# The last three expert rows in quarters, and the gates by feature halves

## The chip, the cores and the metric

The program runs on all eight NeuronCores of one Trainium2 chip, the same program on each, with no traffic between the cores. Each core computes the output of its own 64 tokens. A core has five engines with queues of their own: PE (matrix products), DVE and ACT (elementwise work), POOL (here almost only the issuer of indirect DMAs) and SP (the issuer of plain DMAs). The metric is device time in microseconds (us) of the slowest core. Before the change it was 373.31 us, the median of three runs (373.25 to 374.0).

## What is computed

```python
def peer_ffn(xn, w_q, subkeys, u_tab, v_tab):        # one block of 128 tokens
    qh = (xb @ w_q).reshape(PEER_BLOCK, PEER_HEADS, 2, PEER_DK // 2)
    sc = jnp.einsum('thpd,hpnd->thpn', qh, subkeys)
    ...                                              # top 16 of each half, top 16 of the pairs -> top, e
    gate = jax.nn.softmax(top, axis=-1)
    act = jnp.einsum('thkd,td->thk', u_tab[e], xb)
    hid = gate * jax.nn.gelu(act, approximate=False)
    return jnp.einsum('thk,thkd->td', hid, v_tab[e])

h = h + jnp.concatenate([o_gla, o_att], axis=-1) @ w_out[i]
h = h + peer_ffn(rms_norm(h, norm_ffn[i]), peer_wq[i], peer_subkeys[i], peer_u[i], peer_v[i])
gate = jax.nn.sigmoid(rms_norm(h, norm_ple[i]) @ w_ple_gate[i])
h = h + (p[i] @ w_ple[i]) * gate
return rms_norm(h, final_norm)
```

A linear attention and a band attention stand ahead of this. Each token then picks 8 x 16 = 128 experts out of 16384. An expert is a row of 1024 numbers u, with which the token's vector is multiplied, and a row of 1024 numbers v, which is added to the token with the weight gate x gelu(u . x). What follows the experts is short: a norm, a 1024 x 1024 gate matrix, a sigmoid, the embedding, a last norm.

## The kernel before, in words

A core has 64 tokens and two groups of four heads, so the 128 partitions hold 64 tokens x 2 head groups, and one step handles one expert for each of the 128 partitions: 64 steps in all (PAIRS = 64, in four rounds of 16). I call what a step fetches **a row**: 128 partitions x 2048 numbers, u in the first 1024, v in the second 1024, 1 MB in all. Six row buffers form a ring (RING = 6). Rows are counted from 0, so the last three are 61, 62 and 63, in buffers 1, 2 and 3.

A row passes four engines:

- POOL issues its indirect DMA (line 487) once row j - 6 has been added (the wait on `s_val`, line 485).
- DVE multiplies u by the token's vector and sums up (`weigh`, line 1404), ACT takes the gelu of the sum (line 1022), DVE makes from it a 128 x 128 diagonal matrix (line 1409, four buffers).
- PE multiplies the diagonal with v, in two feature halves of 512, and accumulates into `acc[0]` and `acc[1]`, PSUM banks 6 and 7 (line 784). Each of these f32 products appears in the records as two passes, so a whole row is four passes.

The last two rows (PARTED = 2) are fetched in parts: the u halves of 62 and 63, then the v halves (lines 490 to 497). POOL reaches these lines only after the ring waits of *all* rows, the last of which wants row 57 added. The indices of the parts stand in `last_parts`, made by DVE in the last round.

What stands behind the rows:

- ACT copies `acc[0]` to H (line 1037), DVE copies `acc[1]` (line 1455).
- PE transposes each half (line 799, four small transposes a half), ACT rounds the transposed half to the high part of `X2` (line 1041), DVE makes its low part (line 1458). `s_x2l` 5 and 6 say that the first and the second half are ready.
- ACT computes the norm of H meanwhile (lines 977 and 979) and loads the sigmoid's table (line 1046).
- PE multiplies `X2` with the gate matrix: four units g0 to g3 of 256 columns, each with eight feature blocks d of two products (high and low weights, lines 527 and 528), 64 products in all. ACT scales a finished unit (line 863), PE folds it back to feature-major form (`fold_t`, line 538), ACT takes the sigmoid (line 1052), DVE adds and squares (lines 1466 to 1471).

Each engine executes in the order in which its code is written; there is no planner. The order on PE and the semaphores decide what runs when.

## Time and profile before

| what | value |
|---|---|
| median of three runs | 373.31 us (373.25 to 374.0) |
| the profiled execution's own time | 374.25 us |
| its span on the slowest core (core 7) | 372.4 us |
| spans of the eight cores | 366.8 to 372.4 us |
| busy on the slowest core | PE 82%, DVE 66%, ACT 34%, POOL 26% |
| bytes moved | 106.60 MB, mean 286 GB/s |
| row additions on PE (line 784) | 130.6 us busy, 256 passes |
| `weigh` on DVE (line 1404) | 78.3 us busy, 64 of 1223 ns |

A span runs from a core's first to its last instruction; the execution's own time also holds what lies around it, here 1.85 us. Busy shares are means over stages with different limits. The change concerns only the last 30 us of the span, so the timeline of that stretch says more than the shares do. All clock times below are counted from the start of the span of the core named.

### The profile page before, as it was taken

Reading aid. Unit: us, or ns where it says so; the run is one execution under the profiler, and the core shown is the slowest. Engines: PE = TensorE matmul, PEld = TensorE weight load, DVE = VectorE, ACT = ScalarE, POOL = GpSimd, SP = SyncE. Lnnn points to the kernel's source line nnn. Section 1 sums busy time; section 2 is a strip of 40 time slices with the busy share of each in tenths; the row PEclk is TensorE's granted clock in tenths of the full one; section 3 lists DMA queues with packets and bytes.
Section 4 is the critical chain, followed back from the end, with each engine's and each line's share of the span. In section 5 each row is a group of like instructions: output and inputs, shape, how many; then the busy total and the mean of one; then the engine's idle time right before and its main releaser. Section 6 shows DMA issues by size and latency. Waiting matters only on the chain.

```text
span 372.4 us, 4368 instructions; the slowest of 8 cores (366.8 to 372.4 us)
## 1 busy us (share of the span) xinstructions
PE 305.4 (82%) x1472; PEld 207.2 (56%) x1472; DVE 245.0 (66%) x684; ACT 125.2 (34%) x244; POOL 96.4 (26%) x104
## 2 busy tenths in 40 slices
PE   4999999997999999966668896577986696666795
PEld 3788899977899998822223562233642232222284
DVE  1762299899565739457885538875868866886615
ACT  3674187626534434201120010313011204440063
POOL 3420008400000003333333333333234333334004
PEclk9999999999899999999898999989998989999998
DMA  7999759829981989999999999999999999999500
GB/s 179 302 335 324 219 195 327 286 86 296 328 297 63 373 259 330 341 331 336 338 335 332 344 323 320 340 341 331 333 333 334 333 334 333 335 331 324 216 2 28
DMA packets 17973, 106.60 MB, mean 286 GB/s; under 512 B 2464, under 2 KB 3616, under 8 KB 6688
## 3 DMA queue, kind: packets, MB, share of 16 engines
q0 software_dynamic: 9504, 67.11, 53.2%
q1 hardware_dynamic: 8448, 39.21, 32.3%
q8 instruction: 12, 0.20, 0.3%
...
## 4 chain that ended last, share of the span: by engine, by line
PE 41%; DMA 35%; DVE 16%; ACT 4%; issue 3%; POOL 1%; SPq 0%; DVEq 0%; POOLq 0%; ACTq 0%
DMA expert_row<-uv,expert 30%; PE bank L555 10%; PE bank L784 7%; DVE expert_row L1404 6%; PE bank L628 4%; DMA x_rows_again<-x 3%; PE bank L527 2%; DVE diag L1409 2%; PE bank L528 2%; PE bank L639 2%; DMA gains_t<-gains_t 2%; PE bank L538 2%; PE bank L515 1%; DVE hit L1382 1%; PE bank L516 1%
## 5 line engine op out<-in xcount | busy, mean ns | idle before, releaser
L784 PE MATMUL bank<-expert_row,diag 128*128 128x512 f32 x256 | 130.6, 643 | 52.5 <-DVE diag L1409 52.2
L784 PEld LDWEIGHTS bank<-expert_row,diag 128*128 128x128 f32 x256 | 46.9, 200 | 127.4 <-issue 125.9
L1404 DVE SCALAR_TENSOR_TENSOR expert_row<-expert_row,xf 128x1024 f32<-128x1024 f32 x64 | 78.3, 1223 | 35.9 <-DMA expert_row<-uv,expert 35.7
L487 POOL DMA_INDIRECT expert_row<-uv,expert x62 | 66.1, 1066 | 137.0 <-PE bank L784 119.8
L1022 ACT ACTIVATE gelu<-acts 128x1 f32<-128x1 f32 x64 | 13.0, 203 | 155.7 <-DVE expert_row L1404 155.6
L1409 DVE TENSOR_SCALAR diag<-dup,gelu,gate 128x128 f32<-128x128 f32 x64 | 26.5, 414 | 23.7 <-ACT gelu L1022 23.0
L1077 DVE TENSOR_TENSOR w_low<-w_raw,w_high 128x2048 fp32r<-128x2048 f32 x13 | 30.1, 2314 | 4.3 <-ACT w_high L845 4.3
L845 ACT ACTIVATE w_high<-w_raw 128x2048 fp32r<-128x2048 f32 x13 | 24.6, 1907 | 2.2 <-PE bank L628 2.2
L736 PEld LDWEIGHTS bank<-h_gained_t,w_raw 128*128 128x128 f32 x192 | 22.9, 192 | 3.8 <-issue 3.8
L736 PE MATMUL bank<-h_gained_t,w_raw 128*128 128x64 f32 x192 | 22.6, 272 | 0.0
L527 PE MATMUL bank<-w_high,own_split 128*128 128x256 f32 x88 | 22.2, 290 | 0.3 <-DVE w_low L1077 0.2
L528 PE MATMUL bank<-w_low,own_split 128*128 128x256 f32 x88 | 21.5, 281 | 0.0
L628 PE MATMUL bank<-gla_scores_t,x_rows_again 128*128 128x256 f32 x64 | 17.0, 416 | 2.5 <-DMA x_rows_again<-x 2.5
L515 PE MATMUL bank<-w_high,xg_t_high 128*128 128x256 f32 x64 | 18.3, 287 | 0.0
L516 PE MATMUL bank<-w_low,xg_t_high 128*128 128x256 f32 x64 | 18.1, 283 | 0.0
L517 PE MATMUL bank<-w_high,xg_t_low 128*128 128x256 f32 x64 | 18.1, 283 | 0.0
L527 PEld LDWEIGHTS bank<-w_high,own_split 128*128 128x128 f32 x88 | 16.6, 188 | 1.1 <-DVE w_low L1077 0.7
L465 POOL TENSOR_SCALAR bias<-valid,bias_far 128x320 f32<-128x320 f32 x4 | 8.2, 2059 | 33.2 <-DMA bias<-bias_near 33.2
L528 PEld LDWEIGHTS bank<-w_low,own_split 128*128 128x128 f32 x88 | 16.6, 189 | 0.0
L555 PE MATMUL bank<-xg_t_high,first_high 128*128 128x512 f32 x48 | 13.6, 423 | 3.5 <-ACT first_high L877 3.5
L471 POOL COPY x_own_t<-x_own_t_in 128x512 f32<-128x512 f32 x1 | 0.6, 608 | 61.0 <-PE bank L528 61.0
L1100 DVE TENSOR_TENSOR first_low<-x_t_first_weights,first_high 128x768 fp32r<-128x768 f32 x8 | 7.6, 955 | 11.6 <-ACT first_high L877 11.6
...
## 6 DMA issues: line engine op xcount, KB each, us to landing
...
```

What stands on the lines that cost most here:

```text
L487: nc.gpsimd.indirect_dma_start(row[j % RING][:], None, ins["uv"], bass.IndirectOffsetOnAxis(ap=expert[:, j:j + 1], axis=0)).then_inc(s_row ...
L515: mm(o, XH[:, d, tok[t]], wh[s][:, d, :], start=(d == 0), stop=False)
L527: mm(o, split[:, d, :], wh[n][:, d, :], start=(opens and d == which[0]), stop=False)
L528: last = mm(o, split[:, d, :], wl[n][:, d, :], start=False, stop=(ends and d == which[-1]))
L555: last = mm(ps.at(name)[:], (FH if u_high else FL)[:, u, d, col], x[:, d, :], start=(d == 0 and made is s_hi0), stop=(d == ND - 1 and made ...
L628: last = mm(ps.at(("ax", d))[:, 0:UC], XA[t][:, d * P:(d + 1) * P], AT[:, :, t * CHUNK:(t + 1) * CHUNK], start=(t == 0), stop=(t == NT - 1))
L736: last = mm(ps.at(name)[:, side * CHUNK:(side + 1) * CHUNK], raw[n][:, d, side * DK:(side + 1) * DK], HT[:, d, :], start=(d == 0), stop=(d ...
L784: last = mm(acc[half][:], diag[j % DIAGS][:], row[j % RING][:, D + half * SEQ:D + (half + 1) * SEQ], start=False, stop=(j == PAIRS - 1))
L845: A(wh[n][:], raw[n][:], ACT.Copy).then_inc(s_hi, 1)
L1077: V_.tensor_tensor(wl[n][:], raw[n][:], wh[n][:].bitcast(F32), ALU.subtract).then_inc(s_lo, 1)
L1404: V_.scalar_tensor_tensor(out=u, in0=u, scalar=1.0, in1=XF[:], op0=ALU.mult, op1=ALU.mult, accum_out=acts[:, j:j + 1]).then_inc(s_dot, 1)
L1409: V_.tensor_scalar(diag[j % DIAGS][:], dup[:], gel[:, j:j + 1], gate[:, j:j + 1], ALU.mult, ALU.mult)\
```

## The change

Four things change:

1. PARTED is 3. Row 61 is no longer fetched whole; it comes in parts like 62 and 63.
2. There are three parts: the u half (1024 numbers), the first v quarter row (512 numbers, the first feature half of v) and the second. POOL issues u of 61, 62, 63, then first v halves of 61, 62, 63, then second v halves: nine indirect DMAs, each with its own semaphore, where there were one whole row and four parts.
3. PE adds the first feature halves of 61, 62 and 63, then the second half of 61, then does the first four transposes, then adds the second halves of 62 and 63. On DVE the low part of the first half stands ahead of the copy of `acc[1]`.
4. The gates take the first feature half (d 0 to 3) in g0 to g3, then the second half. The second four transposes stand behind g0's first half.

```diff
@@ -80,7 +80,7 @@
 
 RING, DIAGS, H_ROW, UNIT_ROW = 6, 4, 3, 4
 
-PARTED = 2
+PARTED = 3
 
 PSUM_RING = 6
 
@@ -265,7 +265,7 @@
     cv, cr, ce = own("cand_values", [P, NCAND]), own("cand_rest", [P, NCAND]), own("cand_experts", [P, NCAND])
     best, nbest = own("best", [P, ROUNDS, TOPK]), own("neg_best", [P, ROUNDS])
     pos, posf, exf = own("pos", [P, TOPK], U32), own("pos_f", [P, TOPK]), own("expert_f", [P, TOPK])
-    expert, last_parts = own("expert", [P, PAIRS], U32), own("last_expert_parts", [P, 2 * PARTED], U32)
+    expert, last_parts = own("expert", [P, PAIRS], U32), own("last_expert_parts", [P, 3 * PARTED], U32)
     gate, gsum, ginv = own("gate", [P, PAIRS]), own("gate_sum", [P, ROUNDS]), own("gate_inv", [P, ROUNDS])
     acts, gel = own("acts", [P, PAIRS]), own("gelu", [P, PAIRS])
 
@@ -311,7 +311,8 @@
     s_best, s_gexp, s_gate, s_idx, s_sel = sem("best_found"), sem("gate_exp_made"), sem("gate_steps"), \
         sem("experts_found"), sem("select_steps")
     s_row = [sem(f"expert_row_in{j}") for j in range(RING)]
-    s_last_u, s_last_idx = [sem(f"last_expert_u_in{k}") for k in range(PARTED)], sem("last_expert_parts_found")
+    s_last_u, s_last_v0, s_last_v1 = [[sem(f"last_expert_{part}_in{k}") for k in range(PARTED)] for part in ("u", "v0", "v1")]
+    s_last_idx = sem("last_expert_parts_found")
     s_dot, s_gelu, s_diag, s_val = sem("acts_made"), sem("gelu_made"), sem("diag_made"), sem("rows_added")
     s_acc_a, s_acc_d, s_ht = sem("experts_added_act"), sem("experts_added_dve"), sem("h_transposed")
     s_gm, s_hf, s_hs, s_hg = sem("ple_gated"), sem("h_final"), sem("h_final_squared"), \
@@ -487,14 +488,15 @@
                     nc.gpsimd.indirect_dma_start(row[j % RING][:], None, ins["uv"], bass.IndirectOffsetOnAxis(
                         ap=expert[:, j:j + 1], axis=0)).then_inc(s_row[j % RING], 16)
 
-            pool.wait_ge(s_last_idx, 2)
-            for part in range(2):
+            pool.wait_ge(s_last_idx, 3)
+            for part in range(3):
                 for k in range(PARTED):
-                    j = PAIRS - PARTED + k
+                    j, w = PAIRS - PARTED + k, D if part == 0 else SEQ
+                    first = 0 if part == 0 else D + (part - 1) * SEQ
                     nc.gpsimd.indirect_dma_start(
-                        row[j % RING][:, part * D:(part + 1) * D], None, ins["uv"].rearrange("e (h d) -> (e h) d", h=2),
+                        row[j % RING][:, first:first + w], None, ins["uv"].rearrange("e (h d) -> (e h) d", d=w),
                         bass.IndirectOffsetOnAxis(ap=last_parts[:, part * PARTED + k:part * PARTED + k + 1], axis=0))\
-                        .then_inc(s_row[j % RING] if part else s_last_u[k], 16)
+                        .then_inc((s_last_u, s_last_v0, s_last_v1)[part][k], 16)
 
             for d in range(ND):
                 if d % 2 == 0:
@@ -774,17 +776,22 @@
             embed()
             for side in range(2):
                 query(1, 1, side)
+            def add_row(j, half):
+
+                return mm(acc[half][:], diag[j % DIAGS][:], row[j % RING][:, D + half * SEQ:D + (half + 1) * SEQ],
+                          start=False, stop=(j == PAIRS - 1))
+
             for r in range(ROUNDS):
                 for i in range(TOPK):
 
                     j = r * TOPK + i
+                    if j >= PAIRS - PARTED:
+                        break
                     pe.wait_ge(s_row[j % RING], 16 * (j // RING + 1))
                     pe.wait_ge(s_diag, j + 1)
                     for half in range(2):
-                        last = mm(acc[half][:], diag[j % DIAGS][:], row[j % RING][:, D + half * SEQ:D + (half + 1) * SEQ],
-                                  start=False, stop=(j == PAIRS - 1))
-                        if half or j == PAIRS - 1:
-                            last.then_inc(s_val, 1)
+                        last = add_row(j, half)
+                    last.then_inc(s_val, 1)
 
                     if r + 1 < ROUNDS:
                         if r and i < 4:
@@ -793,12 +800,26 @@
                             key_scores(r + 1)
 
 
-            for g in range(2):
+            def last_half(half, k):
+                pe.wait_ge((s_last_v0, s_last_v1)[half][k], 16)
+                pe.wait_ge(s_diag, PAIRS - PARTED + k + 1)
+                return add_row(PAIRS - PARTED + k, half)
+
+            def transposed(g):
                 pe.wait_ge(s_acc_d if g else s_acc_a, 1)
                 for d in range(4):
                     last = nc.tensor.transpose(acc[g][:, d * CHUNK:(d + 1) * CHUNK],
                                                H[0:CHUNK, (4 * g + d) * P:(4 * g + d + 1) * P], ident[0:CHUNK, 0:CHUNK])
                 last.then_inc(s_ht, 1)
+
+            for k in range(PARTED):
+                last = last_half(0, k)
+            last.then_inc(s_val, 1)
+            last_half(1, 0)
+            transposed(0)
+            for k in range(1, PARTED):
+                last = last_half(1, k)
+            last.then_inc(s_val, 1)
 
             def squares(k):
                 if k == 0:
@@ -813,18 +834,18 @@
                 fold_t(f"g{k}_t", 11 + k).then_inc(*ps.made(f"g{k}_t"))
 
             pe.wait_ge(s_x2l, 5)
-            halves("g0", U_GATE, X2, range(ND // 2), ends=False)
+            for k in range(4):
+                halves(f"g{k}", U_GATE + k, X2, range(ND // 2), ends=False)
+                if k == 0:
+                    transposed(1)
             pe.wait_ge(s_x2l, 6)
-            halves("g0", U_GATE, X2, range(ND // 2, ND), opens=False)
-            halves("g1", U_GATE + 1, X2)
-            halves("g2", U_GATE + 2, X2)
-            halves("g3", U_GATE + 3, X2, range(2), ends=False)
+            for k in range(3):
+                halves(f"g{k}", U_GATE + k, X2, range(ND // 2, ND), opens=False)
             fold_gate(0)
-            halves("g3", U_GATE + 3, X2, range(2, 4), opens=False, ends=False)
+            halves("g3", U_GATE + 3, X2, range(ND // 2, ND - 1), opens=False, ends=False)
             fold_gate(1)
-            halves("g3", U_GATE + 3, X2, range(4, 7), opens=False, ends=False)
+            halves("g3", U_GATE + 3, X2, range(ND - 1, ND), opens=False)
             fold_gate(2)
-            halves("g3", U_GATE + 3, X2, range(7, 8), opens=False)
             fold_gate(3)
             for k in range(4):
                 squares(k)
@@ -1033,7 +1054,7 @@
                                 high_gate(n, half)
 
 
-            act.wait_ge(s_val, PAIRS)
+            act.wait_ge(s_val, PAIRS - PARTED + 1)
             A(H[:, 0:SEQ], acc[0][:], ACT.Copy).then_inc(s_acc_a, 1)
 
             for g in range(2):
@@ -1439,9 +1460,9 @@
                             found(r + 1, FOUND, TOPK)
                             if r + 1 == ROUNDS - 1:
 
-                                for part in range(2):
+                                for part, (n, first) in enumerate(((2.0, 0.0), (4.0, 2.0), (4.0, 3.0))):
                                     V_.tensor_scalar(last_parts[:, part * PARTED:(part + 1) * PARTED],
-                                                     exf[:, TOPK - PARTED:TOPK], 2.0, float(part), ALU.mult, ALU.add)\
+                                                     exf[:, TOPK - PARTED:TOPK], n, first, ALU.mult, ALU.add)\
                                         .then_inc(s_last_idx, 1)
                         elif i == 12:
                             gates(r + 1)
@@ -1451,12 +1472,15 @@
                                 low_gate(n, half)
 
 
-            dve.wait_ge(s_val, PAIRS + 1)
-            V_.tensor_copy(H[:, SEQ:D], acc[1][:]).then_inc(s_acc_d, 1)
-            for g in range(2):
+            def h_low(g):
                 dve.wait_ge(s_x2h, 4 + g + 1)
                 V_.tensor_tensor(X2[:, 4 * g:4 * g + 4, CHUNK:2 * CHUNK], acc[g][:, 0:UC].rearrange("p (d t) -> p d t", d=4),
                                  X2[:, 4 * g:4 * g + 4, 0:CHUNK].bitcast(F32), ALU.subtract).then_inc(s_x2l, 1)
+
+            h_low(0)
+            dve.wait_ge(s_val, PAIRS - PARTED + 2)
+            V_.tensor_copy(H[:, SEQ:D], acc[1][:]).then_inc(s_acc_d, 1)
+            h_low(1)
             invert(NT + 1)
 
             dve.wait_ge(*ps.was_read("value"))
```

PE, behind the row additions of row 60, before. `expert_row1` to `expert_row3` are rows 61 to 63, `bank6` and `bank7` the first and second feature half, `L799` the transposes:

```order
L784 MATMUL bank6<-expert_row1_55,diag1_85 128x512 [waits diag_made,expert_row_in1]
L784 MATMUL bank7<-expert_row1_55,diag1_85 128x512
L784 MATMUL bank6<-expert_row2_56,diag2_86 128x512 [waits diag_made,expert_row_in2]
L784 MATMUL bank7<-expert_row2_56,diag2_86 128x512
L784 MATMUL bank6<-expert_row3_57,diag3_87 128x512 [waits diag_made,expert_row_in3]
L784 MATMUL bank7<-expert_row3_57,diag3_87 128x512
L799 MATMUL bank6<-ident_138,h_61 128x64 [waits experts_added_act]
L799 MATMUL bank6<-ident_138,h_61 128x64 x3
L799 MATMUL bank7<-ident_138,h_61 128x64 [waits experts_added_dve]
L799 MATMUL bank7<-ident_138,h_61 128x64 x3
L527 MATMUL bank4<-w_high24_113,own_split_144 128x256 [waits bank_free4,weights_low,own_low]
L528 MATMUL bank4<-w_low24_130,own_split_144 128x256
```

PE, the same place, now. `last_expert_v0_in` and `last_expert_v1_in` are the semaphores of the first and the second v halves:

```order
L781 MATMUL bank6<-expert_row1_55,diag1_85 128x512 [waits diag_made,last_expert_v0_in0]
L781 MATMUL bank6<-expert_row2_56,diag2_86 128x512 [waits diag_made,last_expert_v0_in1]
L781 MATMUL bank6<-expert_row3_57,diag3_87 128x512 [waits diag_made,last_expert_v0_in2]
L781 MATMUL bank7<-expert_row1_55,diag1_85 128x512 [waits diag_made,last_expert_v1_in0]
L811 MATMUL bank6<-ident_138,h_61 128x64 [waits experts_added_act]
L811 MATMUL bank6<-ident_138,h_61 128x64 x3
L781 MATMUL bank7<-expert_row2_56,diag2_86 128x512 [waits diag_made,last_expert_v1_in1]
L781 MATMUL bank7<-expert_row3_57,diag3_87 128x512 [waits diag_made,last_expert_v1_in2]
L529 MATMUL bank4<-w_high24_113,own_split_144 128x256 [waits bank_free4,weights_low,own_low]
L530 MATMUL bank4<-w_low24_130,own_split_144 128x256
L529 MATMUL bank4<-w_high24_113,own_split_144 128x256
L530 MATMUL bank4<-w_low24_130,own_split_144 128x256
```

Each row's two halves stood together, and all eight transposes stood ahead of the gates. Now the first halves stand together; three of the six additions and four of the transposes come behind the last row's first half, and the other four transposes behind g0's first four blocks.

PE, at the first folds (L538, L540), before. `w_high_116` and `w_low_133` are g3's weights:

```order
L527 MATMUL bank<-w_high_116,own_split 128x256
L528 MATMUL bank<-w_low_133,own_split 128x256
L527 MATMUL bank<-w_high_116,own_split 128x256
L528 MATMUL bank<-w_low_133,own_split 128x256
L538 MATMUL bank<-dup,halves_190 128x64 x2
L527 MATMUL bank<-w_high_116,own_split 128x256
L528 MATMUL bank<-w_low_133,own_split 128x256
L527 MATMUL bank<-w_high_116,own_split 128x256
L528 MATMUL bank<-w_low_133,own_split 128x256
L538 MATMUL bank<-dup,halves_190 128x64 x2
L527 MATMUL bank<-w_high_116,own_split 128x256
L528 MATMUL bank<-w_low_133,own_split 128x256
```

PE, at the first folds, now. `w_high_115` and `w_low_132` are g2's weights, `L529` and `L530` the products:

```order
L529 MATMUL bank<-w_high_115,own_split 128x256
L530 MATMUL bank<-w_low_132,own_split 128x256
L529 MATMUL bank<-w_high_115,own_split 128x256
L530 MATMUL bank<-w_low_132,own_split 128x256
L540 MATMUL bank<-dup,halves_190 128x64 x2
L529 MATMUL bank<-w_high_116,own_split 128x256
L530 MATMUL bank<-w_low_133,own_split 128x256
L529 MATMUL bank<-w_high_116,own_split 128x256
L530 MATMUL bank<-w_low_133,own_split 128x256
L529 MATMUL bank<-w_high_116,own_split 128x256
L530 MATMUL bank<-w_low_133,own_split 128x256
L540 MATMUL bank<-dup,halves_190 128x64 x2
```

Of g3's sixteen products four stood ahead of the first fold and twelve behind it; now eight (its first four blocks) stand ahead and eight behind. Between the first and the second fold there were four and are six, between the second and the third six and are two.

POOL, the end of its list of DMAs, before:

```order
L487 DMA expert_row0_54<-uv,expert_219 128x2048 [waits rows_added]
L487 DMA expert_row1_55<-uv,expert_219 128x2048 [waits rows_added]
L494 DMA expert_row2_56<-uv,last_expert_parts_220 128x1024 [waits last_expert_parts_found,rows_added]
L494 DMA expert_row3_57<-uv,last_expert_parts_220 128x1024
L494 DMA expert_row2_56<-uv,last_expert_parts_220 128x1024
L494 DMA expert_row3_57<-uv,last_expert_parts_220 128x1024
```

POOL, the same place, now:

```order
L488 DMA expert_row0_54<-uv,expert_219 128x2048 [waits rows_added]
L496 DMA expert_row1_55<-uv,last_expert_parts_220 128x1024 [waits rows_added,last_expert_parts_found]
L496 DMA expert_row2_56<-uv,last_expert_parts_220 128x1024
L496 DMA expert_row3_57<-uv,last_expert_parts_220 128x1024
L496 DMA expert_row1_55<-uv,last_expert_parts_220 128x512
L496 DMA expert_row2_56<-uv,last_expert_parts_220 128x512
L496 DMA expert_row3_57<-uv,last_expert_parts_220 128x512
L496 DMA expert_row1_55<-uv,last_expert_parts_220 128x512
L496 DMA expert_row2_56<-uv,last_expert_parts_220 128x512
L496 DMA expert_row3_57<-uv,last_expert_parts_220 128x512
```

The whole row 61 (2048 numbers a partition) has become three parts, and it is issued behind the wait that rows 62 and 63 already had.

## Rows read from the trace of the kernel before

**Rows 1.** The page's chain that ended last: shares of the span by engine.

```profile
PE 41%; DMA 35%; DVE 16%; ACT 4%; issue 3%; POOL 1%; SPq 0%; DVEq 0%; POOLq 0%; ACTq 0%
```

**Rows 2.** Cores: span, mean granted TensorE clock.

```profile
core 3: 372.0 us, clock 0.953
...
core 7: 372.4 us, clock 0.968
```

**Rows 3.** Timeline, DVE, core 7: start, duration, line, tiles, idle before and releaser.

```profile
344.37 1.23 DVE L1404 SCALAR_TENSOR_TENSOR expert_row<-expert_row,xf 128x1024 f32<-128x1024 f32 x1 [1.68 <-DMA expert_row<-uv,expert]
...
346.87 1.22 DVE L1404 SCALAR_TENSOR_TENSOR expert_row<-expert_row,xf 128x1024 f32<-128x1024 f32 x1 [0.57 <-DMA expert_row<-uv,expert]
...
348.71 1.22 DVE L1404 SCALAR_TENSOR_TENSOR expert_row<-expert_row,xf 128x1024 f32<-128x1024 f32 x1
...
352.11 0.35 DVE L1409 TENSOR_SCALAR diag<-dup,gelu,gate 128x128 f32<-128x128 f32 x1 [0.34 <-ACT gelu L1022]
```

**Rows 4.** Timeline, DVE, core 3: the same of rows 60 and 61.

```profile
343.24 1.22 DVE L1404 SCALAR_TENSOR_TENSOR expert_row<-expert_row,xf 128x1024 f32<-128x1024 f32 x1 [1.09 <-DMA expert_row<-uv,expert]
...
346.31 1.23 DVE L1404 SCALAR_TENSOR_TENSOR expert_row<-expert_row,xf 128x1024 f32<-128x1024 f32 x1 [0.98 <-DMA expert_row<-uv,expert]
```

**Rows 5.** Timeline, POOL, core 7: the last indirect DMAs, first part to last.

```profile
333.10 0.94 POOL L487 DMA_INDIRECT expert_row<-uv,expert  x1 [2.42 <-PE bank L784]
339.54 0.94 POOL L494 DMA_INDIRECT expert_row<-uv,last_expert_parts  x1 [5.50 <-PE bank L784]
...
343.16 0.94 POOL L494 DMA_INDIRECT expert_row<-uv,last_expert_parts  x1 [0.27 <-issue]
```

**Rows 6.** Line 494, the four parts: from issue to landing, min, median, max.

```profile
DMA to landing us min/median/max: 8.6/8.6/8.7
```

**Rows 7.** DMA issues by line: count, KB each, median us to landing.

```profile
out_t<-out_t SPq DMA_DIRECT2D x2, 128.0 KB, 1.8
```

**Rows 8.** Windows, core 7: busy by engine; last three: PE clock, DMA share, GB/s.

```profile
348.00:350.00 2.00, 1.46 (x4) 0.61 (x4) 1.59 (x5) 0.24 (x2) 0.00 (x0) 1.00 0.63 258
...
351.00:352.00 1.00, 1.00 (x3) 0.41 (x3) 0.76 (x2) 0.20 (x1) 0.00 (x0) 1.00 0.03 12
```

**Rows 9.** Timeline, PE, core 7: last rows, transposes, first gate product.

```profile
348.94 5.62 PE L784 MATMUL bank<-expert_row,diag 128*128 128x512 f32 x12 [0.54 <-DVE diag L1409]
354.49 0.46 PE L799 MATMUL bank<-ident,h 64*128 64x64 f32 x4
355.34 0.46 PE L799 MATMUL bank<-ident,h 64*128 64x64 f32 x4 [0.39 <-DVE h L1455]
355.88 0.39 PE L527 MATMUL bank<-w_high,own_split 128*128 128x256 f32 x1
```

**Rows 10.** Timeline, PE, core 7: the first and the third fold of the gates.

```profile
362.22 0.55 PE L538 MATMUL bank<-dup,halves 128*128 128x64 f32 x4
...
364.30 0.56 PE L538 MATMUL bank<-dup,halves 128*128 128x64 f32 x4
```

**Rows 11.** Timeline, PE, core 0: its rows 62 and 63.

```profile
345.68 3.70 PE L784 MATMUL bank<-expert_row,diag 128*128 128x512 f32 x8 [1.21 <-DMA expert_row<-uv,last_expert_parts]
```

**Rows 12.** Timeline, ACT, core 7: copy of H, high part, norm's end, third sigmoid.

```profile
353.73 0.60 ACT L1037 ACTIVATE h<-bank 128x512 f32<-128x512 f32 x1 [1.74 <-PE bank L784]
...
355.83 0.39 ACT L1041 ACTIVATE own_split<-bank 128x256 fp32r<-128x256 f32 x1 [0.47 <-PE bank L799]
...
360.28 0.82 ACT L863 ACTIVATE halves<-bank,rstd 128x256 f32<-128x256 f32 x2
...
364.89 0.28 ACT L1052 ACTIVATE ple_gate<-bank 128x128 f32<-128x128 f32 x1 [0.89 <-PE bank L538]
```

**Rows 13.** Timeline, DVE, core 7: the copy of the second half of H.

```profile
354.59 0.69 DVE L1455 COPY h<-bank 128x512 f32<-128x512 f32 x1 [2.14 <-PE bank L784]
```

**Rows 14.** Timeline, PE, core 7: two row additions in the second round.

```profile
178.28 5.50 PE L784 MATMUL bank<-expert_row,diag 128*128 128x512 f32 x8 [2.27 <-DVE diag L1409]
```

**Rows 15.** Windows, core 7, the stretch in which they ran.

```profile
178.30:181.70 3.40, 3.40 (x4) 1.12 (x4) 3.06 (x21) 0.20 (x1) 0.00 (x0) 0.50 0.96 318
```

## The prediction

> **What bounds the kernel now.** I read the page's chain first, then the cores, then the timelines of DVE, POOL and PE over the last 30 us, and last the DMA views. The chain is PE 41%, DMA 35%, DVE 16% [rows 1]: over most of the span the rows' DMA stream sets the pace, and the change leaves that stream alone up to row 60. The slowest cores are 7 (372.4 us) and 3 (372.0 us) [rows 2]. On core 7 the DVE waits for row 60 (start 344.37) and row 61 (346.87, after 0.57 us of waiting for the DMA); rows 62 (348.71) and 63 then follow without a wait, 1.84 us apart, the time of one `weigh` with its gelu and its diagonal [rows 3]. The last diagonal starts at 352.11 and takes 0.35 us. I call its end **T** = 352.46. The twelve passes of rows 61 to 63 on PE run from 348.94 for 5.62 us to 354.56, which is T + 2.10 [rows 9], as PE follows the DVE row by row. From T on the chain is PE, ACT and DVE by turns: the end of the stream is where a change of order can pay or cost. The DMA engines are nearly done by then: 0.63 busy in 348 to 350, 0.03 in 351 to 352 [rows 8].
>
> **The change part by part, on core 7.**
>
> *Row 61 as parts.* The row was issued at 333.10; now its u half goes out with the parts at 339.54, since POOL stands behind the ring waits until then [rows 5]. It doesn't starve: the queue is in order, row 60 is seen only at 344.37 and row 61 2.5 us later [rows 3], so a megabyte takes 2.5 us there, and half of one about 1.25 us: u of row 61 lands at about 345.6. The DVE is free of row 60 at 344.37 + 1.84 = 346.21. So `weigh` of 61 starts at 346.21 and not 346.87: T comes **0.66 us earlier**, 351.80. On core 3 the same sum gives more: row 60 at 343.24, row 61 at 346.31 [rows 4], DVE free at 345.08, u landed at about 346.31 - 1.25 = 345.06: 1.23 us. If the half came no earlier than the whole did it would be 0. I take core 7's 0.66, since it is the slowest, and keep 0 and 1.23 as ends.
>
> *Nine issues for five.* Four parts went out from 339.54 to 343.16, 1.21 us apart [rows 5]. Nine end with an issue at 339.54 + 8 x 1.21 = 349.2. The second v half of row 63 is wanted at T + 3.3 (next part), 355.1. Its time to landing no row shows, since the four parts, 8.6 us each [rows 6], had row 60 and 61 ahead of them. The lower bound is the plain output DMA, 1.8 us [rows 7]: it would land at 351.0. The upper is 8.6: 357.8, 2.7 us late. By bytes it would be the old end, for the total is the same: 343.16 + 8.6 = 351.8. I take 352, hidden, because the DMA share of 0.03 there [rows 8] says that it has no queue ahead. The first v halves are wanted at about 348.3, 350.0 and 351.9. At 0.6 us per quarter after u of 63 (about 348.1) they land at 348.7, 349.4 and 350.0; the 0.4 us of wait at the first is absorbed, since the next diagonal is not there before 350.0.
> The Trainium skill speaks against this edit: "DMA: Bandwidth & Descriptors", Rules for kernel authors, asks for 1 MiB or more per DMA, and its Anatomy of one DMA gives about 2.0 us fixed plus bytes over 436 GB/s for one issued here. If the fixed part added up, four more DMAs would cost 8 us. The trace disagrees with adding it up: four parts issued 1.21 us apart all took 8.6 us [rows 5, 6], so they overlap. For the last quarter alone (256 KB) the page makes an estimate of 2.6 us, a landing at 351.8.
>
> *Order on PE behind T.* Before, T to the first gate product: 355.88 - 352.46 = 3.42 us [rows 9]. A row at a time was added as its diagonal came, so only one row's four passes stood behind T. Now the second halves of 61 and 62, which ran in time that PE spent waiting for the DVE, stand behind T as well. The sum: first half of 63 and second half of 61 are four passes; eight passes with none between take 3.70 us on core 0 [rows 11], 0.44 apart with a last one of 0.6, so the four are seen out at T + 2.10 as before and the next can be issued 0.15 us sooner, T + 1.95. The first transposes follow ACT's copy, which starts at 353.73 = T + 1.27, by 0.76 us (354.49) [rows 9, 12]: T + 2.03, as before. They take 0.46 us at most. Then four more passes: T + 2.45 + 4 x 0.44 = T + 4.2. The gates start **0.8 us later** against T. The first half of `X2` is ready by T + 3.4 (as before) and no longer matters. The copy of `acc[1]` moves from T + 2.13 (354.59) [rows 13] to T + 4.35.
>
> *Second transposes inside g0.* They start 0.75 us after that copy does (355.34 against 354.59) [rows 9, 13]: T + 5.1, about when g0's first eight products are through (T + 5.3). They take PE's time now and cost **0.4 us** (0.46 in the row). ACT's high part starts 0.49 us behind them (355.83 against 355.34), T + 5.8, and takes 0.39 us, DVE's low part about as long: the second half of `X2` is ready at T + 6.7, while PE has the first halves of g1 to g3 until T + 8.6: no stall.
>
> *More products ahead of the first fold.* The first fold came at 362.22, 52 products after 355.88 [rows 9, 10]: 0.12 us each. Now 56 stand ahead of it: **+0.5 us**. The first fold is at T + 9.76 + 0.8 + 0.4 + 0.5 = T + 11.45, 363.25 (before 362.22). Between first and third fold there are 8 products in place of 10: **-0.25 us**. The third fold is at 364.30 + 0.8 = 365.1. What follows hangs on it unchanged: its sigmoid starts 0.59 us behind (364.89) [rows 12], then the last unit's scaling, its fold, the last norm, the store.
>
> *ACT's norm* starts after the second high part. That part to the first scaled unit is 360.28 - 355.83 = 4.45 us [rows 12]; now it is T + 5.8 + 4.45 = T + 10.25, and one scaling takes 0.41 us (0.82 for two): T + 10.7, 0.8 us ahead of the fold. Hidden; what it costs if the cover goes is a rival's matter.
>
> **Sum** on core 7: -0.66 + 0.8 + 0.4 + 0.5 - 0.25 = **+0.8 us**, span 373.2. With core 3's gain of 1.23 it is +0.2 us, from 372.0 to 372.2. The profiled execution is 374.25 us, 1.85 above its span, and 0.94 above the median of the runs shown; I carry the difference over. Which core is slowest and how far row 61 trails row 60 varies from run to run, so I take +0.6: 373.31 + 0.6 = **373.9 us**.
>
> **Rivals.**
>
> *B, the nine issues end too late.* The POOL queue becomes the bound: a part waits for its issue, not its bytes. For it: 8.6 us in rows 6 is all that is shown of such DMAs, and 349.2 + 8.6 is 2.7 us past the need. Against it: the backlog ahead of those. Price +0.5 to +2.7 on top: 374.4 to 376.6.
>
> *C, the granted clock falls.* PE now works half of the time between 348.3 and T (one half of 0.9 us per 1.84 us of DVE) where it worked nearly all of it. In the second round PE sat idle 2.27 us, and the eight passes behind took 5.50 us for 3.70 [rows 11, 14] at a granted clock of 0.50 [rows 15], which is 1.2 GHz. Against it: the longest idle time now is about 0.95 us. Price 5.50 - 3.70 = 1.8: 375.7 us. The Trainium skill ("TensorE: Matmul & The Clock Gate", Loop structure matters more than you think) names the same danger: matmul bursts with long waits between run cold. By it the change goes the wrong way; the rows above show the waits that were long enough.
>
> *D, faster: the bytes of v were the wait.* On core 0 PE waited 1.21 us for the v half of row 62 and then had eight passes left [rows 11]. Where that is the state of the slowest core, first halves of v that come earlier remove the 1.21 us, T comes 1.23 us earlier with row 61's u, and the costs of 1.45 stay: -1.23 - 1.21 + 1.45 = -1.0, 372.3 us. It decides from the point where PE's wait for v exceeds some 1 us on the slowest core. Against it: cores 7 and 3 are the late ones and core 7 has its twelve passes in one piece [rows 9]; core 0's passes end at 349.4, 5 us before core 7's, so what it gains doesn't count.
>
> **How the numbers follow.** What a measurement of this kernel can tell from no change is about 0.2%, 0.75 us. Forecast: 0.62, with its own range +0.0 to +1.2, 373.3 to 374.5. B 0.13, C 0.06, D 0.16, the rest 0.03. Slower by over 0.2% (above 374.06): some 0.20 of the forecast's 0.62, all of C, most of B: 0.38. Faster by over 0.2% (below 372.56): most of D, 0.13. Within: 0.49. The range takes in D's value nearly and B's and C's lower part: 372.5 to 375.3.
>
> **What would show each step.** T: `weigh` of row 61 some 1.9 us behind that of row 60, not 2.5 to 3. The first gate product 4.2 us after the last diagonal, not 3.4. Second transposes in one piece behind g0's first eight products, with no idle time ahead of over 0.1 us. First fold at T + 11.4. No wait of PE for `last_expert_parts` DMAs behind T. Wrong would be: PE waiting on a DMA at the second halves (B), a clock of 0.5 after 350 (C), a T that moved by 2 us or more on the slowest core (D), or a first fold later than T + 11.8, which would mean that ACT's norm has become the bound.

## The result, and the profile after

The changed kernel took 376.75 us (median of 17 runs, 375.31 to 378.77), the kernel before 374.46 us in the runs beside it (17 runs, 373.11 to 377.02). The ratio is **1.0062, 95% interval 1.0041 to 1.0082: 2.3 us slower**, where I had forecast 0.6. On the 373.31 us of the first measurement this is 375.6, just above the 375.3 at which my range ends.

The profiled execution took 378.33 us. These are two of its cores:

```profile
core 2: 376.5 us, clock 0.960
...
core 7: 366.2 us, clock 0.982
```

The page's chain that ended last, shares of the span:

```profile
PE 44%; DMA 27%; DVE 16%; ACT 5%; issue 4%; POOL 3%; SPq 0%; DVEq 0%; POOLq 0%; ACTq 0%
```

Before it was DMA 35% and POOL 1% [rows 1]. POOL's 3% is one line of the program, the issues of the parts. They are the first thing to read, in POOL's timeline on core 2 (start, duration, then the idle time before):

```profile
332.51 0.94 POOL L488 DMA_INDIRECT expert_row<-uv,expert  x1 [4.62 <-PE bank L781]
341.79 0.94 POOL L496 DMA_INDIRECT expert_row<-uv,last_expert_parts  x1 [8.35 <-PE bank L781]
343.04 1.60 POOL L496 DMA_INDIRECT expert_row<-uv,last_expert_parts  x1 [0.30 <-issue]
344.94 0.94 POOL L496 DMA_INDIRECT expert_row<-uv,last_expert_parts  x1 [0.30 <-issue]
346.18 0.95 POOL L496 DMA_INDIRECT expert_row<-uv,last_expert_parts  x1 [0.30 <-issue]
347.44 1.52 POOL L496 DMA_INDIRECT expert_row<-uv,last_expert_parts  x1 [0.30 <-issue]
349.26 1.93 POOL L496 DMA_INDIRECT expert_row<-uv,last_expert_parts  x1 [0.30 <-issue]
351.50 1.52 POOL L496 DMA_INDIRECT expert_row<-uv,last_expert_parts  x1 [0.30 <-issue]
353.32 0.95 POOL L496 DMA_INDIRECT expert_row<-uv,last_expert_parts  x1 [0.30 <-issue]
354.58 0.95 POOL L496 DMA_INDIRECT expert_row<-uv,last_expert_parts  x1 [0.30 <-issue]
```

From the start of the first of the nine issues to the start of the last are 12.8 us, a pitch of 1.6 us and not the 1.21 of rows 5, as four of them last 1.52 to 1.93 us. The view of that line gives the way to landing, which had been 8.6 us behind a full queue [rows 6]:

```profile
DMA to landing us min/median/max: 3.5/4.5/6.1
```

PE's timeline on core 2 shows who waits:

```profile
347.33 1.96 PE L781 MATMUL bank<-expert_row,diag 128*128 128x512 f32 x4 [0.55 <-DVE diag L1430]
351.14 1.98 PE L781 MATMUL bank<-expert_row,diag 128*128 128x512 f32 x4 [1.86 <-DMA expert_row<-uv,last_expert_parts]
353.68 1.13 PE L781 MATMUL bank<-expert_row,diag 128*128 128x512 f32 x2 [0.56 <-DMA expert_row<-uv,last_expert_parts]
355.50 1.12 PE L781 MATMUL bank<-expert_row,diag 128*128 128x512 f32 x2 [0.69 <-DMA expert_row<-uv,last_expert_parts]
356.55 0.46 PE L811 MATMUL bank<-ident,h 64*128 64x64 f32 x4
356.94 1.12 PE L781 MATMUL bank<-expert_row,diag 128*128 128x512 f32 x2
358.40 1.13 PE L781 MATMUL bank<-expert_row,diag 128*128 128x512 f32 x2 [0.34 <-DMA expert_row<-uv,last_expert_parts]
358.97 0.68 PE L529 MATMUL bank<-w_high,own_split 128*128 128x256 f32 x1
...
366.65 0.56 PE L540 MATMUL bank<-dup,halves 128*128 128x64 f32 x4
```

The four waits sum to 3.45 us. The last three are for quarters that POOL has only just issued: the sixth issue ends at 351.19 and its products start at 353.68, the seventh at 353.02 and 355.50, the ninth at 355.53 and 358.40, that is 2.5 to 2.9 us behind the end of an issue. Little stands in the DMA queues by then. Windows of core 2 (last three columns: PE's granted clock, DMA share, GB/s):

```profile
342.00:344.00 2.00, 1.61 (x4) 0.68 (x4) 1.48 (x3) 0.14 (x1) 1.70 (x2) 1.00 0.56 160
...
346.00:348.00 2.00, 1.46 (x4) 0.47 (x3) 1.66 (x4) 0.20 (x1) 1.52 (x2) 1.00 0.90 291
...
350.00:352.00 2.00, 0.86 (x2) 0.31 (x3) 1.66 (x4) 0.20 (x1) 1.70 (x2) 1.00 0.55 180
...
356.00:358.00 2.00, 2.00 (x8) 0.62 (x6) 0.42 (x1) 0.38 (x1) 0.00 (x0) 1.00 0.60 172
358.00:360.00 2.00, 1.66 (x9) 1.12 (x9) 0.43 (x1) 0.00 (x0) 0.00 (x0) 1.00 0.00 0
```

The queues run low once between the first two parts (342 to 344), and the engines are half idle from 350 on and still not done until 358, for the same bytes that were through by 351 before [rows 8]. It is rival B: a part waits for its issue, not for its bytes.

And T? DVE's timeline on core 2, `weigh` of rows 60 to 63 and the last diagonal:

```profile
345.08 1.23 DVE L1425 SCALAR_TENSOR_TENSOR expert_row<-expert_row,xf 128x1024 f32<-128x1024 f32 x1 [0.40 <-DMA expert_row<-uv,expert]
...
346.92 1.22 DVE L1425 SCALAR_TENSOR_TENSOR expert_row<-expert_row,xf 128x1024 f32<-128x1024 f32 x1
...
349.15 1.23 DVE L1425 SCALAR_TENSOR_TENSOR expert_row<-expert_row,xf 128x1024 f32<-128x1024 f32 x1
...
350.98 1.22 DVE L1425 SCALAR_TENSOR_TENSOR expert_row<-expert_row,xf 128x1024 f32<-128x1024 f32 x1
...
352.55 0.52 DVE L1430 TENSOR_SCALAR diag<-dup,gelu,gate 128x128 f32<-128x128 f32 x1 [0.34 <-ACT gelu L1043]
...
359.57 0.69 DVE L1482 COPY h<-bank 128x512 f32<-128x512 f32 x1 [1.68 <-PE bank L781]
```

Row 61 follows row 60 by 1.84 us, as predicted. But row 62 follows by 2.23: its u half went out in the stretched issue at 343.04. The row here names no releaser; on cores 5, 6 and 7 the same row names the DMA of a part. And the last diagonal takes 0.52 us for 0.35. T is 353.07.

**A yardstick.** Which core is slowest changes from run to run, and the spans scatter by more than the effect: 366.8 to 372.4 us over the cores of before. The stretch from the start of row 60's `weigh` to the end of the span scatters less, 28.0 to 30.3 us over the same cores, so I cut each core's trace into three pieces there, and take the median of the eight cores for each piece and for the sum:

| kernel | row 60 to T | T to first fold | fold to end | sum | against before | measured (ratio x 373) |
|---|---|---|---|---|---|---|
| before | 8.80 | 9.87 | 10.19 | 28.82 | | |
| after | 8.02 | 13.42 | 9.89 | 31.10 | **+2.3** | **+2.3** |
| parts only | 8.48 | 15.36 | 10.20 | 34.04 | +5.2 | +5.6 |
| order only | 8.83 | 11.54 | 9.89 | 30.54 | +1.7 | +1.1 |
| six issues | 8.26 | 14.37 | 9.89 | 32.63 | +3.8 | +3.1 |
| parts early | 7.44 | 11.58 | 9.87 | 29.05 | +0.2 | 0.0 |
| diagonals, two inputs | 7.88 | 12.58 | 9.89 | 30.54 | +1.7 | +1.9 |
| two rows | 8.83 | 10.80 | 9.91 | 29.58 | +0.8 | +1.0 |
| row 61 split | 8.21 | 10.28 | 10.20 | 28.69 | -0.1 | -0.6 |
| row 61 held | 8.88 | 9.88 | 10.22 | 29.11 | +0.3 | -0.5 |
| early, old order | 7.58 | 11.95 | 10.20 | 29.89 | +1.1 | +0.8 |
| u of 62 early | 8.78 | 10.25 | 10.18 | 29.18 | +0.4 | -0.3 |

It follows the timed ratios within 0.8 us, and the half widths of their intervals are 0.8 to 1.6 us, so the tail is where the time goes. Differences of less than that are not told apart by it. The medians hold one thing more: on some cores PE's granted clock falls to 0.50 in the tail and the first fold comes some 2 us or more later (see rival C at the end). The rest of this document uses this table.

### The profile page after: what moved, and what is told of

Its sections match the earlier page's. It is cut to its first block, busy times and chain, and to the rows that moved or that the text cites. A ratio compares the mean times of both kernels' runs of the same rounds, so it can differ in the third digit from the quotient of the medians.

```text
span 376.5 us, 4377 instructions; the slowest of 8 cores (365.5 to 376.5 us)
## 1 busy us (share of the span) xinstructions
PE 306.4 (81%) x1472; PEld 206.8 (55%) x1472; DVE 246.6 (65%) x685; ACT 125.0 (33%) x244; POOL 105.2 (28%) x108
## 4 chain that ended last, share of the span: by engine, by line
PE 44%; DMA 27%; DVE 16%; ACT 5%; issue 4%; POOL 3%; SPq 0%; DVEq 0%; POOLq 0%; ACTq 0%
DMA expert_row<-uv,expert 21%; PE bank L557 9%; PE bank L781 7%; DVE expert_row L1425 6%; PE bank L630 4%; PE bank L738 4%; POOL expert_row L496 3%; DMA x_rows_again<-x 3%; PE bank L529 2%; DVE diag L1430 2%; PE bank L530 2%; DMA gains_t<-gains_t 2%; PE bank L641 2%; DVE hit L1403 2%; PE bank L540 2%
## 5 line engine op out<-in xcount | busy, mean ns | idle before, releaser
L781 PEld LDWEIGHTS bank<-expert_row,diag 128*128 128x128 f32 x256 | 46.1, 198 | 131.0 <-issue 123.7
L488 POOL DMA_INDIRECT expert_row<-uv,expert x61 | 68.1, 1117 | 133.3 <-PE bank L781 115.9
L1430 DVE TENSOR_SCALAR diag<-dup,gelu,gate 128x128 f32<-128x128 f32 x64 | 27.4, 428 | 23.4 <-ACT gelu L1043 23.0
L529 PE MATMUL bank<-w_high,own_split 128*128 128x256 f32 x88 | 22.5, 294 | 0.2 <-DVE w_low L1098 0.2
L530 PE MATMUL bank<-w_low,own_split 128*128 128x256 f32 x88 | 21.5, 281 | 0.0
L529 PEld LDWEIGHTS bank<-w_high,own_split 128*128 128x128 f32 x88 | 16.6, 188 | 1.2 <-DVE w_low L1098 0.7
L530 PEld LDWEIGHTS bank<-w_low,own_split 128*128 128x128 f32 x88 | 16.6, 189 | 0.3 <-issue 0.2
## 6 DMA issues: line engine op xcount, KB each, us to landing
keys_t<-keys_t SPq DMA_DIRECT2D x1, 1024.0 KB, 13.1
```

The lines of the kernel that those rows point to most:

```text
L488: nc.gpsimd.indirect_dma_start(row[j % RING][:], None, ins["uv"], bass.IndirectOffsetOnAxis(ap=expert[:, j:j + 1], axis=0)).then_inc(s_row ...
L529: mm(o, split[:, d, :], wh[n][:, d, :], start=(opens and d == which[0]), stop=False)
L530: last = mm(o, split[:, d, :], wl[n][:, d, :], start=False, stop=(ends and d == which[-1]))
L781: return mm(acc[half][:], diag[j % DIAGS][:], row[j % RING][:, D + half * SEQ:D + (half + 1) * SEQ], start=False, stop=(j == PAIRS - 1))
L1430: V_.tensor_scalar(diag[j % DIAGS][:], dup[:], gel[:, j:j + 1], gate[:, j:j + 1], ALU.mult, ALU.mult)\
```

## The experiments

All ratios are to the kernel before, run beside each.

**1. The parts alone.** All nine parts as in the changed kernel; PE, ACT and DVE in the order of before.

```diff
             for k in range(PARTED):
-                last = last_half(0, k)
-            last.then_inc(s_val, 1)
-            last_half(1, 0)
+                for half in range(2):
+                    last = last_half(half, k)
...
             transposed(0)
-            for k in range(1, PARTED):
-                last = last_half(1, k)
-            last.then_inc(s_val, 1)
+            transposed(1)
...
```

> The changed kernel's nine issues, with the order of before on PE (rows one by one, all transposes, then the gates as before). Theory I (the POOL queue: nine issues of 1.2 to 1.6 us and some 3.8 us from issue to landing set when the last v quarter is there): as slow as the changed kernel or slower, +2 to +3.5 us on before, with PE waiting for part DMAs behind the last diagonal. Theory O (the order on PE costs, the parts don't): within 0.5 us of before.

Ratio 1.0149 (1.0106 to 1.0191), +5.6 us: far slower than the whole change, and more than the +2 to +3.5 us expected. PE on core 0, the slowest:

```profile
345.18 2.02 PE L781 MATMUL bank<-expert_row,diag 128*128 128x512 f32 x2 [2.08 <-DMA expert_row<-uv,last_expert_parts]
349.19 5.98 PE L781 MATMUL bank<-expert_row,diag 128*128 128x512 f32 x10 [2.00 <-DMA expert_row<-uv,last_expert_parts]
355.11 0.46 PE L811 MATMUL bank<-ident,h 64*128 64x64 f32 x4
```

Row by row, PE needs the second quarter of row 61, the seventh issue, before it may touch row 62: after two passes it stands still, and ten passes are left when the quarter is there. And the clock falls, on all eight cores, which is a part of this price that the expectation did not have: the ten passes take 5.98 us, where ten at full clock take 4.73 (experiment 9). Windows of core 0:

```profile
344.00:346.00 2.00, 0.82 (x1) 0.45 (x2) 1.52 (x5) 0.31 (x2) 1.70 (x2) 0.82 0.63 182
346.00:348.00 2.00, 1.20 (x2) 0.00 (x0) 0.52 (x1) 0.10 (x1) 1.62 (x2) 0.50 0.52 150
...
350.00:352.00 2.00, 2.00 (x4) 0.76 (x3) 0.00 (x0) 0.00 (x0) 0.00 (x0) 0.50 0.44 129
```

So the late parts, with the clock that falls behind them, are what costs, and the new order on PE hides much of it.

**2. The order alone.** Orders of the changed kernel, DMAs of before (row 61 whole, then four parts).

```diff
-                if j < PAIRS - PARTED:
+                if j < PAIRS - 2:
...
-            for part in range(3):
-                for k in range(PARTED):
+            for part in range(2):
+                for k in range(2):
...
```

> The order of the changed kernel on PE, ACT and DVE, with the DMAs of before (row 61 whole, then two u and two v halves). Theory O, by the sum of the prediction without the gain of row 61's u: +1.4 us on before where the slowest core does not wait for v. Theory I: within 0.5 us of before; all of the loss is in the issues.

Ratio 1.0029 (1.0005 to 1.0052). On the cores 1, 3, 4 and 7, where PE waits for no part behind T and the clock stays full, the copy of `acc[1]` starts at T + 4.44, the first gate product at T + 3.84, the first fold at T + 11.53, and the rest is 0.3 us shorter. The prediction had T + 4.35, T + 4.2, T + 11.45 and -0.25. The order costs about what its sum said (+1.4; the interval of the ratio is +0.2 to +1.9 us). On cores 2, 5 and 6 the granted clock fell to 0.50 and the first fold is at T + 13.1 to 13.5; they are not the slow cores.

**3. Six issues.** Changed kernel, with the v halves of the three rows whole.

```diff
-            for part in range(3):
+            for part in range(2):
...
-                    j, w = PAIRS - PARTED + k, D if part == 0 else SEQ
-                    first = 0 if part == 0 else D + (part - 1) * SEQ
+                    j, w = PAIRS - PARTED + k, D
+                    first = part * D
...
```

> The changed kernel with v of rows 61 to 63 in one DMA each: six issues in place of nine, PE's order as changed. Theory I: the last issue is some 4 us earlier, PE no longer waits for its landing behind the last diagonal, and the time falls by 1.5 to 2.5 us against the changed kernel, to +0 to +1 us on before. Theory O: as the changed kernel.

Ratio 1.0084 (1.0057 to 1.0111), where I expected the loss to go: three issues less gave nothing back. The last issue is only 7.3 us behind the first (12.3 with nine; both are medians of the cores), but the first v piece is now 512 KB that no product can begin before it has landed whole, and it is the fourth issue. PE on the slowest core, 2, has all of the first eight passes behind it (PE's timeline, then that of its weight loads):

```profile
349.05 6.06 PE L781 MATMUL bank<-expert_row,diag 128*128 128x512 f32 x8 [4.25 <-DVE diag L1430]
...
349.05 0.50 PEld L781 LDWEIGHTS bank<-expert_row,diag 128*128 128x128 f32 x2 [5.08 <-DMA expert_row<-uv,last_expert_parts]
```

The releaser named is the last diagonal (its end is 349.02), but the eight passes begin with row 61, whose diagonal had long been there. The weight loads ahead of the passes name the DMA of a part, and so does the view of the parts' line:

```profile
who waited for it (us, times):
  PEld bank L781: 6.3, 3
...
DMA to landing us min/median/max: 4.5/5.5/6.2
```

The first passes, which could have run at 345, wait to 349, and run at a granted clock of 0.5 until 353.8. Here the issue is not the only bound: this v half was issued at 342.96 to 344.73, and the DMA engines were 0.84 to 0.99 busy from 344 to 350, so it probably also waited for the bytes ahead of it.

```profile
348.00:350.00 2.00, 0.95 (x1) 0.50 (x2) 0.68 (x3) 0.20 (x1) 0.00 (x0) 0.50 0.99 352
```

So the count of issues alone doesn't decide; when the *first* v piece goes out and lands matters as much.

**4. The same nine parts, two of them earlier.** The u halves of rows 61 and 62 go out as soon as each one's own ring wait has passed; the other seven as before.

```diff
+                else:
+                    if j == PAIRS - PARTED:
+                        pool.wait_ge(s_last_idx, 3)
+                    part_in(0, j - PAIRS + PARTED)
...
-            for part in range(3):
+            for part in range(1, 3):
```

> The changed kernel, but the u halves of rows 61 and 62 are issued as soon as their own ring waits have passed, not behind row 63's. Theory I: two issues leave the end of the queue, the last v quarter is issued 2.5 to 3.2 us earlier and the time falls by 2 to 2.5 us against the changed kernel, to about that of before. Theory O: as the changed kernel.

Ratio 1.0000 (0.9979 to 1.0022): the whole loss is gone with bytes, count of DMAs and all orders unchanged. POOL on its slowest core, 2:

```profile
330.13 1.18 POOL L477 DMA_INDIRECT expert_row<-uv,last_expert_parts  x1 [0.30 <-issue]
332.25 0.99 POOL L477 DMA_INDIRECT expert_row<-uv,last_expert_parts  x1 [0.94 <-PE bank L787]
335.67 0.99 POOL L477 DMA_INDIRECT expert_row<-uv,last_expert_parts  x1 [2.42 <-PE bank L787]
...
344.96 1.52 POOL L477 DMA_INDIRECT expert_row<-uv,last_expert_parts  x1 [0.30 <-issue]
```

From the last ring wait (335.67) to the last issue are 9.3 us, not 12.8. PE waits 0.27 us for a part on that core, and the first fold is at T + 11.53, exactly the order's own cost. By the yardstick T comes 1.36 us sooner than before, the order costs +1.71 and -0.32: zero. The waits are not gone everywhere: PE waits 2.8 to 3.3 us for parts on cores 3, 5 and 7, the granted clock falls to 0.50 there and the first fold is at T + 13.5 to 14.1, but these cores end 5 to 6 us before the slowest.

**5. What stretches an issue?** In POOL's rows of the changed kernel above each long issue ends 0.46 or 0.47 us behind the start of a diagonal (344.18, 348.49, 350.72, 352.55), and those diagonals take 0.51 or 0.52 us where 0.35 is the usual time. The Trainium skill ("SBUF — State Buffer", SBUF: two separate sides) has a mechanism for this: the descriptors of such a DMA are written by GpSimd's cores, which are locked out of a port while DVE runs an operation in its two-port form. So I gave the last eight diagonals a second tensor input:

```diff
-                V_.tensor_scalar(diag[j % DIAGS][:], dup[:], gel[:, j:j + 1], gate[:, j:j + 1], ALU.mult, ALU.mult)\
-                    .then_inc(s_diag, 1)
+                if j >= PAIRS - 8:
+                    V_.scalar_tensor_tensor(out=diag[j % DIAGS][:], in0=dup[:], scalar=gel[:, j:j + 1],
+                                            in1=gate[:, j:j + 1].broadcast_to([P, P]), op0=ALU.mult, op1=ALU.mult)\
+                        .then_inc(s_diag, 1)
...
```

> The changed kernel with the last eight diagonals made by a DVE instruction with two tensor inputs (the gate as a broadcast second input) in place of the one-input form. In the changed kernel's trace every part issue longer than 0.95 us ends 0.05 us before the end of a diagonal. Theory P (the one-input diagonal keeps POOL from finishing its issue): the nine issues all take 0.94 to 1.0 us, the last is 2 to 2.5 us earlier after the first, and the time falls by some 2 us against the changed kernel, to +0 to +0.5 us on before. Rival (something else stretches them, or they end with any DVE instruction): mean issue stays at 1.2 to 1.28 us and the time at +2.3 us.

Ratio 1.0052 (1.0021 to 1.0082), no better than the change. On core 0 the last diagonal and the issue that runs beside it (DVE's and POOL's timelines):

```profile
339.29 0.35 DVE L1431 SCALAR_TENSOR_TENSOR diag<-dup,gelu,gate 128x128 f32<-128x128 f32 x1 [0.34 <-ACT gelu L1043]
```

```profile
338.23 1.53 POOL L496 DMA_INDIRECT expert_row<-uv,last_expert_parts  x1 [0.30 <-issue]
```

The diagonal has its 0.35 us back, the issue still takes 1.53 and still ends 0.47 us behind the diagonal's *start*. So the form of the diagonal decides the diagonal's own stretching, and going from one input to two doesn't free POOL.

The traces point at the instruction ahead, `weigh`. In the changed kernel 31 of the 72 part issues are long (1.21 to 2.00 us). Every one of them starts 0.05 to 0.84 us after the start of a `weigh` and ends 0.80 to 0.83 us behind the end of that `weigh`. On core 2 the issue at 349.26 lies in the `weigh` from 349.15 to 350.38 and ends at 351.19. The other 41 start in the first 0.03 us of a `weigh`, more than 1.0 us into one or outside, and take 0.93 to 1.02 us, even where a diagonal starts beside them (341.79, with one at 341.90). Since a diagonal starts 1.56 to 1.58 us behind the start of its `weigh`, "0.47 us behind the diagonal's start" says the same as "0.82 us behind the end of `weigh`", and the diagonal need not be involved. By the same section of the Trainium skill an operation with two SBUF inputs also takes the shared port, against a GpSimd operation that reads SBUF. `weigh` has two inputs in SBUF and the issue reads its row numbers from there, which would fit; the new diagonal has two inputs too, so this experiment put one form that may hold POOL in the place of another. That `weigh` is the cause is argued, not shown: no run changed `weigh`, and in the other kernels a dozen issues that start outside a `weigh` are long too, most of them 1.12 to 1.23 us.

**6. Two rows only.** Changed kernel with PARTED = 2: row 61 whole ahead of the hold, six parts, new order.

```diff
-PARTED = 3
+PARTED = 2
```

> The changed kernel with PARTED = 2: row 61 whole and in time, six parts of rows 62 and 63, all orders as changed (first halves of 62 and 63, second half of 62, transposes, second half of 63). Theory I (what costs is the late issue of row 61 and the length of the list behind it): the first of the parts is no earlier, but a megabyte is already in the queue, so the last part lands 3.7 us earlier than in the changed kernel, and one second half less stands behind the last diagonal: gate 0.9 us earlier against it than 3.84. Time +0 to +0.8 us on before. Theory of the late v quarters alone: as the changed kernel, +2.3 us.

Ratio 1.0026 (0.9995 to 1.0056). No core waits for a part by more than 0.49 us, the copy is at T + 3.58, the first fold at T + 10.80. The first gate product is at T + 3.42, 0.4 us earlier than 3.84 and not the 0.9 expected, which is the place that it had before. Two rows leave one pass pair less behind T, and the last of six parts is issued 6.8 us behind the first (median). T gains nothing (8.83): row 61 is whole.

**7. Row 61 split, nothing held.** Kernel before, row 61 as u and v issued at its own ring wait, u of 62 at its own.

```diff
+                    if j == PAIRS - 3:
+                        pool.wait_ge(s_last_idx, 2)
+                        part_in(0, 0)
+                        part_in(1, 0)
+                    else:
+                        part_in(0, j - PAIRS + 3)
```

> The kernel before, in its own orders, with row 61 in a u and a v DMA (both issued where the whole row was) and the u half of row 62 issued as soon as its own ring wait has passed. If the gain of the early u half is real and free of the order's cost: weigh of row 61 starts 1.83 us behind that of row 60 on the slow cores, T is 0.6 to 1.2 us earlier, the passes end 0.3 to 1 us earlier, time -0.2 to -0.8 us on before (0.998 to 0.9995). Rival: the bytes of v bind instead, PE waits for v of 62, and the time is as before.

Ratio 0.9985 (0.9961 to 1.0008), not told from no change. `weigh` of row 61 comes 1.86 us behind row 60 (median; 3.19 before), but row 62 then 2.56 behind row 61 (1.84 before): the u half in front has taken its time from the next one. Half of the gain of an early half is only moved. The rest, T 0.59 us earlier, is nearly lost behind it: T to the first fold is 0.41 us longer, as PE now waits 1.2 us for v on the median core (0.09 before). That is what the rival said.

**8. Row 61 whole, but held.** Kernel before, with row 61 issued behind the ring waits of 62 and 63.

```diff
-                if j < PAIRS - PARTED:
+                if j < PAIRS - 3:
...
+            nc.gpsimd.indirect_dma_start(row[(PAIRS - 3) % RING][:], None, ins["uv"], bass.IndirectOffsetOnAxis(
+                ap=expert[:, PAIRS - 3:PAIRS - 2], axis=0)).then_inc(s_row[(PAIRS - 3) % RING], 16)
```

> The kernel before with one thing changed: the whole row 61 is issued behind the ring waits of rows 62 and 63, where the changed kernel issues its u half, and then the four parts as before. Theory H (the hold lets the DMA queues run dry): the DMA share falls to 0.5 to 0.8 in the 3 us behind the hold, row 61 lands 1 to 3 us later than in time, and the time is +1 to +2 us on before. Rival, the step of the prediction (the queue behind row 60 hides it): within 0.4 us of before.

Ratio 0.9987 (0.996 to 1.0014). The +1 to +2 us of theory H are ruled out; at most 0.5 us would fit the interval. Its first two signs do come on some cores: on core 3 the DMA share falls to 0.37 behind the hold (334 to 336), and on cores 3 and 7 row 61 is 4.5 and 4.4 us behind row 60, where the kernel before had 2.5 to 3.5. On the median core it is 3.25 for 3.19. On core 7, the slowest, every distance from T is still that of before. So the hold by itself, with only five issues behind it, does not explain the loss.

**9. Early parts, old order.** Experiment 4's list with PE, ACT and DVE as before.

```diff
             for k in range(PARTED):
-                last = last_half(0, k)
-            last.then_inc(s_val, 1)
-            last_half(1, 0)
+                for half in range(2):
+                    last = last_half(half, k)
...
```

> The nine parts of the changed kernel, the query sides of rows 61 and 62 issued as soon as their own ring waits pass, with PE, ACT and DVE in the order of before. Theory: with the list out early enough (the kernel with the early list and the new order took 0.9979 to 1.0022 of before) the parts are no bound, T comes early as there, and the old order gives back what the new order costs (a kernel with the order alone took 1.0029): copy of the second half at T + 2.1, first gate product at T + 3.4, ratio 0.995 to 0.998. Rival: what made the nine parts dear with the old order (1.0149) was that row 62 wants its second quarter ahead of row 63, so the old order waits for the seventh issue whenever it comes: copy behind T + 3 and PE waits of over 1 us, ratio 1.000 to 1.005.

Ratio 1.0022 (0.999 to 1.0053): the rival was right. PE on core 2:

```profile
345.38 1.13 PE L787 MATMUL bank<-expert_row,diag 128*128 128x512 f32 x2 [0.26 <-DMA expert_row<-uv,last_expert_parts]
347.34 4.73 PE L787 MATMUL bank<-expert_row,diag 128*128 128x512 f32 x10 [0.84 <-DMA expert_row<-uv,last_expert_parts]
```

The copy is at T + 3.59 and the waits sum to 1.10 us on that core. The row order waits for the seventh issue however early the first two are. In these runs the quarters were of use only with the order that takes first halves first, and that order costs some 1.4 us.

**10. One issue earlier.** Kernel before, u of row 62 at its own ring wait.

```diff
+                else:
+                    if j == PAIRS - PARTED:
+                        pool.wait_ge(s_last_idx, 2)
+                    part_in(0, j - PAIRS + PARTED)
...
+            for k in range(PARTED):
+                part_in(1, k)
```

> The kernel before with one move: the query side of row 62 is issued as soon as its own ring wait passes and not behind that of row 63; four parts, row 61 whole, all orders as before. Theory: the end of the stream hangs on when the last parts go out, so one issue less behind the hold is worth something wherever the DVE or PE waits for row 62: ratio 0.996 to 0.999. Rival: the bytes of rows 60 and 61 ahead in the queues set the landing, and row 62's weigh starts 1.84 us behind row 61's in any case: ratio 1.000, T and all distances from it as before.

Ratio 0.9993 (0.9962 to 1.0025): no difference. With four parts no gain from a shorter list shows. No version here is shown to beat the kernel before.

## Why the prediction was wrong, step by step

- **T earlier by row 61's half** (-0.66, 0 to -1.23). Right in kind and size: -0.78 by the yardstick. The row 61 to 60 distance fell from 3.19 to 1.84 us, which is 1.35, and some 0.6 us of that came back, 0.30 at row 62 (2.14 us behind row 61 for 1.84) and 0.17 in the last diagonal, which the prediction didn't have. Core 7, from which I took 2.5 us, had the shortest such distance of all cores.
- **The order on PE, the transposes, the products ahead of the fold, between the folds** (+0.8, +0.4, +0.5, -0.25: +1.45). The sum was right: T to fold +1.67, fold to end -0.30 in experiment 2. The split was off by some tenths: the gates start at T + 3.84 for 4.2, and from there to the first fold it takes 1.35 us more than before, where 0.9 were forecast. That the two errors cancel is luck.
- **"Nine issues for five", hidden: the step that failed.** The last quarter was to land 3.1 us before it was wanted (352 against 355.1, T = 351.8). On core 2 its products start at T + 5.3, where T + 3.3 was wanted: 2.0 us late. The 5.1 us between are three terms. The pitch: last issue 12.8 us behind the first, not 9.7 (3.1 us). The landing: 3.8 us behind the start of the issue, where I took 2.8 (1.0 us). The start: the list begins 11.3 us ahead of T (341.79), where the sum had 12.3 (339.54 against 351.8): 1.0 us. The 2.0 us are found again in the copy of `acc[1]`, at T + 6.50 for 4.35, and in the first fold, at T + 13.58 for 11.45.
- **Where I could have seen it.** The pitch was read off core 7. Two of its four issues had a diagonal start beside them, but none started in the first 1.0 us of a `weigh` (the third, at 341.95, started 1.20 us into one), so none was stretched. Core 3, the second slowest, had issues of 1.96 and 1.69 us among its four in the same trace. And the argument "by bytes it is the old end, 351.8" assumed a full queue to the end. A queue that is fed at 256 KB per 1.6 us, some 160 GB/s, runs half empty: 158 to 182 GB/s from 350 to 358, where the same core moved 332 to 352 from 336 to 342.
- **The Trainium skill's rule against small DMAs** ("DMA: Bandwidth & Descriptors", Rules for kernel authors: 1 MiB or more), which I set aside, pointed the right way: a list of nine small ones was the bound. Larger ones alone were no remedy, though: with v in 512 KB the kernel was no faster (experiment 3), and with the nine small ones issued earlier the loss was gone (experiment 4). The Trainium skill's formula ("DMA: Bandwidth & Descriptors", Anatomy of one DMA), 2.0 us plus bytes over 436 GB/s, 2.6 us for 256 KB, agrees with the 2.5 to 2.9 us here if counted from the *end* of the issue. What added up was not this part but the time on POOL ahead of it.
- **Rival B** came true, at +1.9 us over the order's cost (T to fold 13.42 against 11.54), within its +0.5 to +2.7. I gave it 0.13 because the backlog was to cover it; the queues were low already at the first two parts (0.56 in 342 to 344).
- **Rival C** (clock): on one core of the changed kernel, 7, the eight first passes take 5.40 us behind a wait of 3.02 us. That core ended 10 us before the slowest. In experiments 1 and 3 the clock fell on the slowest core too, and there it is part of the price. With the new order and the DMAs of before (experiment 2) it fell on cores 2, 5 and 6, and in experiment 4 on 3, 5 and 7; in the kernel before, and with two rows only (experiment 6), it fell on none. So the danger named in the rival was real, and that the slowest core of the changed kernel escaped it may be luck. **Rival D** didn't come: PE's waits for parts grew, from 0.09 to 2.71 us on the median core.
